# Weight transfers of 8 blocks in place of 4 in a hybrid encoder block on 8 cores

**Profiler page.** One profiled execution on the slowest core, in us unless ns is written; L12 is line 12 of the kernel. 1 busy time (PEld: TensorE's weight loads), 2 busy tenths in 40 slices (PEclk: granted clock), 3 DMA queues, 4 the chain that ended last, 5 costly groups with the idle time before them and its releaser, 6 DMA issues.

```text
span 158.7 us, 2640 instructions; the slowest of 8 cores (156.9 to 158.7 us)
## 1 busy us (share of the span) xinstructions
PE 149.0 (94%) x710; PEld 122.0 (77%) x710; DVE 129.1 (81%) x154; ACT 117.6 (74%) x151; POOL 10.3 (6%) x26
## 2 busy tenths in 40 slices
PE   6999999999999999999999999999999999999920
PEld 6768887888888887888888888867888888887810
DVE  0677885957999899999976896989798899996961
ACT  3387574879896877889697787899588998855541
POOL 4472004000000000000000000000000000000030
PEclk9999999999999999999999999999999999999996
DMA  4999999999999999999999999999999999995003
GB/s 127 240 306 336 333 304 374 328 337 349 330 355 326 345 351 328 349 339 293 308 349 326 335 363 332 357 337 332 347 344 338 336 339 340 286 313 172 5 0 132
DMA packets 9661, 47.77 MB, mean 301 GB/s; under 512 B 1072, under 2 KB 1456, under 8 KB 5808
## 3 DMA queue, kind: packets, MB, share of 16 engines
q1 hardware_dynamic: 9504, 47.35, 89.7%
q10 hardware_dynamic: 144, 0.26, 0.4%
HBM read 47.09 MB, written 0.52 MB: 300 GB/s over the span
## 4 chain that ended last, share of the span: by engine, by line
PE 86%; DMA 4%; DVE 3%; ACT 2%; issue 1%; SPq 1%; DVEq 0%; ACTq 0%
PE bank L802 70%; DMA raw<-weights 4%; PE bank L817 3%; PE bank L853 3%; PE bank L850 3%; PE bank L859 3%; DVE w_lo L542 2%; ACT w_hi L425 1%; PE bank L886 1%; PE bank L895 1%; PE bank L884 1%; PE bank L915 1%; PE bank L933 1%; PE bank L904 0%; ACT mixer L523 0%
## 5 line engine op out<-in xcount | busy, mean ns | idle before, releaser
L542 DVE TENSOR_TENSOR w_lo<-raw,w_hi 128x1024 fp32r<-128x1024 f32 (+2 forms) x79 | 104.4, 1351 | 17.2 <-ACT w_hi L425 16.2
L425 ACT ACTIVATE w_hi<-raw 128x1024 fp32r<-128x1024 f32 (+2 forms) x79 | 88.7, 1151 | 24.1 <-DMA raw<-weights 18.9
L802 PE MATMUL bank<-w_lo,xt_hi 128*128 128x512 f32 x104 | 31.9, 396 | 0.9 <-DVE w_lo L542 0.4
L802 PE MATMUL bank<-w_hi,xt_hi 128*128 128x512 f32 x104 | 32.5, 403 | 0.1
L802 PE MATMUL bank<-w_hi,xt_lo 128*128 128x512 f32 x104 | 31.3, 391 | 0.0
L802 PEld LDWEIGHTS bank<-w_lo,xt_hi 128*128 128x128 f32 x104 | 19.1, 188 | 6.8 <-issue 3.1
L802 PEld LDWEIGHTS bank<-w_hi,xt_lo 128*128 128x128 f32 x104 | 19.5, 188 | 4.3
L802 PEld LDWEIGHTS bank<-w_hi,xt_hi 128*128 128x128 f32 x104 | 18.5, 189 | 3.9 <-issue 0.7
L802 PE MATMUL bank<-w_lo,left_hi 128*128 128x512 f32 x64 | 19.5, 394 | 0.3 <-DVE w_lo L542 0.3
L802 PE MATMUL bank<-w_hi,left_hi 128*128 128x512 f32 x64 | 19.3, 394 | 0.0
L802 PE MATMUL bank<-w_hi,left_lo 128*128 128x512 f32 x64 | 19.2, 392 | 0.0
(11 more groups left out here) (105 smaller groups left out, 104.5 us busy)
## 6 DMA issues: line engine op xcount, KB each, us to landing
raw<-weights SPq DMA_DIRECT2D x30, 1024.0 KB, 20.4
raw<-weights SPq DMA_DIRECT2D x25, 512.0 KB, 15.7
raw<-weights SPq DMA_DIRECT2D x5, 256.0 KB, 7.4
raw<-head SPq DMA_DIRECT2D x1, 480.0 KB, 3.9
pool_map_head_sb<-pool_map_head SPq DMA_DIRECT2D x1, 320.0 KB, 15.6
raw<-x_t_rest SPq DMA_DIRECT2D x1, 256.0 KB, 7.3
out<-mixer SPq DMA_DIRECT2D x2, 128.0 KB, 2.4
out<-mixer ACTq DMA_DIRECT2D x1, 256.0 KB, 2.5
```

Of the source, the lines that this page charges most:

```text
L425: nc.scalar.activation(w_hi[:, in_split(n)], raw[:, in_raw(n, n + 1)], ACT.Copy).then_inc(w_hi_ready, 1)
L542: nc.vector.tensor_tensor(w_lo[:, in_split(n)], raw[:, in_raw(n, n + 1)], w_hi[:, in_split(n)].bitcast(F32), ALU.subtract).then_inc(w_lo_r ...
L802: done = nc.tensor.matmul(target(p), stationary, moving, start=first and i == 0, stop=last and i == 3 * p.nk - 1)
```

**Starting point.**

| | before |
|---|---|
| time, median of 3 | 160.61 us (160.6 to 161.53) |
| time of the profiled execution | 160.67 us |
| its span on the slowest core | 158.7 us (the 8 cores: 156.9 to 158.7) |
| TensorE busy | 149.0 us (94%) |
| VectorE busy | 129.1 us (81%) |
| ScalarE busy | 117.6 us (74%) |
| granted TensorE clock, mean of each core | 0.985 to 0.994 |
| DMA | 47.77 MB, mean 301 GB/s |
| weight transfers | 30 of 1024 KB, 25 of 512 KB, 5 of 256 KB |
| ScalarE idle before a weight split, released by a transfer | 18.9 us in 25 waits |

**Task.**

```python
def short_gated_conv(h, gate_b, gate_c, conv_w):
    z = gate_c * h
    zp = jnp.pad(z, ((0, 0), (CONV_K - 1, 0), (0, 0)))
    conv = conv_w[0] * zp[:, 0:s] + conv_w[1] * zp[:, 1:s + 1] + conv_w[2] * zp[:, 2:s + 2]
    return gate_b * conv

def reference(x, ...):
    xn = rmsnorm(x, norm_mix_g)
    proj = xn @ w_in                                   # 1024 x 2048: h, gate_b, gate_c, v, 512 each
    y_conv = short_gated_conv(h, gate_b, gate_c, conv_w)
    y_pool = multiscale_causal_pool(v, pool_w, pool_scale)   # trailing means over 2, 4, 8, 16 frames
    x = x + concatenate([y_conv, y_pool]) @ w_out      # 1024 x 1024
    xn = rmsnorm(x, norm_mlp_g)
    hid = square(relu(xn @ w_ff1))                     # 1024 x 4096
    x = x + hid @ w_ff2                                # 4096 x 1024
    return rmsnorm(x, norm_final_g)
```

**Change tried.** Transfers of the stream from block 48 to 151 carry 8 blocks instead of 4 (2 in blocks 136 to 151). Blocks 152 to 155 are one transfer of 4, and the last 20 blocks come in pairs; before, the last 40 did. Early in the stream, the first two of the three remaining h pieces are one transfer of 4 blocks, and the last h piece goes with the first gate c piece in one of 6. Pieces, products and rings stay. The order of the stream stays.

```diff
 TRANSFER_BLOCKS = 4
-SHORT_TRANSFERS = 5 * KB
+LONG_TRANSFERS = range(48, 152)
+SHORT_TRANSFERS = 20
...
-    out = [range(n, n + 1) for n in range(B_END + 1)]
-    first = B_END + 1
+    out = [range(n, n + 1) for n in range(V_END + 1)]
+    out += [range(V_END + 1, V_END + 3), range(V_END + 3, H_END + 2)]
+    first = H_END + 2
     while first < len(PIECES):
-        size = TRANSFER_BLOCKS if BLOCKS - START[first] > SHORT_TRANSFERS else PIECES[first].nk
+        size = 2 * TRANSFER_BLOCKS if START[first] in LONG_TRANSFERS else TRANSFER_BLOCKS
+        if BLOCKS - START[first] <= SHORT_TRANSFERS:
+            size = PIECES[first].nk
...
-            for n in range(V_HALF + 1, V_END + 2):
-                load(n)
-            for n in range(V_END + 2, H_END + 2):
-                load(n)
+            for t in range(V_HALF + 1, TRANSFER_OF[H_END + 1] + 1):
+                load(t)
             sp.dma_start(pool_map_head[:, :], map_in).then_inc(pool_map_landed, 16)
-            for t in range(H_END + 2, len(TRANSFERS)):
+            for t in range(TRANSFER_OF[H_END + 1] + 1, len(TRANSFERS)):
                 load(t)
```

**Forecast.** From 27 us on, TensorE and the 16 DMA engines were taken to be both full. A 1.9 us TensorE pause less about 0.6 us for larger packets and early landings gave 161.9 us, range 160.1 to 164.0.

**Outcome.** Change in run time: +1.7%.

The changed kernel takes 163.75 us in the median of five executions (162.35 to 163.9), the kernel before 160.61 us beside it (160.55 to 161.53). The ratio is 1.0172, with a 95% interval of 1.0133 to 1.021: slower by 1.7%, some 2.8 us by the ratio and 3.1 us by the medians. The profiled execution of the changed kernel took 162.64 us, its slowest core spans 160.7 us (159.1 to 160.7 over the cores), and that of before took 160.67 us with a span of 158.7 us.

A forecast was written before the change was run, and what follows sets the result against it.

The forecast's parts named there:

- the 0.6 us set against the pause: Credit of about 0.6 us against TensorE's 1.9 us, for fewer, larger packets and transfers that land a little early.
- the early h and c transfers: Early in the stream: TensorE takes 1.1 us per block there against 0.77 for the transfer, so they cost nothing.
- one pause for all cores: Around 110 us the forecast priced a single TensorE pause, 1.9 us, with no separate figure per core.
- What bounds the kernel, and how it gets slower: From 27 us on TensorE and the DMA engines are both full; the first pair is released 3.1 us later.
- The pause: Around 110 us: slack 1.2 us against a delay of 3.1 us, so TensorE stands 1.9 us and never regains it.
- The tail: End of the stream: the last 20 blocks still come in pairs, so the tail should be no longer.
- The sum: Whole kernel: a 1.9 us pause less about 0.6 us of credit, giving 161.9 us, 1.3 us slower than before.
- The strongest way to the other side: 16 KB packets lift all cores' rate by 3% or so; the stream ends 4 us earlier, time 159.3 us.

**Why the prediction was wrong in its size.**

The kernel was forecast at 161.9 us, 1.3 us slower than before, in a range of 160.1 to 164.0. It took 163.75 us: slower, as forecast, and inside the range, but by 2.8 us by the ratio, more than twice the forecast.

The main cause of the slowdown: a transfer of 8 blocks releases its first block about 3 us later than one of 4, and late in the stream, at blocks 112 to 151, TensorE had less slack than that (1.3 us at block 112, in the mean of the cores), so it stood. With every long transfer cut in two, and still issued together, the kernel took 160.38 us against 160.83 us (ratio 0.9977), against 1.0172 as changed. With long transfers only up to block 111, eight of the thirteen, it took 160.74 us against 160.50 us (ratio 1.0025); that the rest lies with the five late ones follows by difference only.

- **The step that failed: the 0.6 us set against the pause.** The forecast took them off for larger packets and for transfers that land early. From 60 to 140 us the eight cores moved 334 to 336 GB/s before and 337 to 340 after, 1.1% more in the mean; cut in two it was 335 to 339, so only half of even that goes with the longer rows. The stretches up to block 145 show no gain at all, and at most the 0.4 us by which the tail became shorter can be put to this credit. The Trainium skill (Perfetto Trace Analysis, "DMA Optimizations") says that batching, for example from 2 KB to 4 or 8 KB, can improve throughput much; this stream already went in rows of 4 and 8 KB, and from 8 to 16 KB the traces show that 1.1%, in one execution of each. The same section says that splitting a transfer may let some of the work start sooner, and that the whole may then be done sooner where the transfer engines are generally idle; here they were full, and with the transfers cut in two the first piece still became usable 2.9 us earlier on core 7 and the kernel was back at 0.9977 of before.
- **A second step that failed: the early h and c transfers, forecast to cost nothing.** They cost 0.5 us: TensorE's first transposes after the in-projections moved from 43.17 to 43.7 us, and stood at 43.20 with that part undone. The argument was that TensorE takes 1.1 us a block there and the stream 0.77. But the delay arises in the h blocks themselves, between 15 us (15.0 before, 15.1 after) and 25 us (25.1 and 25.6): the argument compared two rates and left out how soon the first h block was wanted after it landed, and the first split of the late h pieces starts at 18.6 instead of 17.0 us. Which step behind that split hands the delay on to TensorE was not isolated.
- **A third: one pause for all cores.** The forecast priced the pause of one core, and the time is that of the slowest. The stretch of blocks 104 to 119 took 12.3 to 14.0 us by core, where most took 11.4 before. Over its five executions the changed kernel's cores span 159.95 us in the mean and the slowest 161.3; the kernel before, in 28 executions on other chips, 157.9 and 158.7. So the mean core lost 2.1 us and the slowest 2.6.
- **What bounds the kernel, and how it gets slower.** Forecast: TensorE and the transfer engines both full, the first piece of a transfer 3.1 us later, a pause of TensorE that it can't win back. This held: at block 112 the work behind the split starts 2.8 us later than before in the mean of the cores, and 2.7 us later than with the transfers cut in two.
- **The pause.** Forecast: slack of 1.2 us, pause of 1.9 us. The stretches with the two pauses grew by 1.66 + 0.30 = 1.96 us. That this is so close is partly luck. The slack was worked out at 113 us, for block 128, and the pause came one chunk earlier, at block 112, where ScalarE's two squares (1.4 us) stand between the split and the activations. There the slack was 1.3 us in the mean of the cores, but 0.2 to 2.1 by core, and measured from TensorE's own progress the block was 2.2 us later, not 3.1, as TensorE came 0.6 us late itself; that makes 0.9 us of pause, and smaller waits behind it and at block 144 the rest. With the squares moved ahead of the wait, blocks 104 to 119 took 11.8 us instead of 13.2, but the time stayed at 1.0133 of before, since the last long transfer (block 144) was then late on its own: one late transfer hides another.
- **The tail, forecast no longer than before.** It became shorter, 21.85 against 22.28 us, in all four kernels here that have transfers of 4 or 8 up to block 155 and TensorE at full speed, since TensorE no longer met small waits there. Whether the longer transfers or a TensorE that comes later made them go is not shown.
- **The sum.** Forecast +1.3 us; the products end 2.1 us later in the mean of the profiled cores (0.54 + 0.02 + 1.66 + 0.30 - 0.43), as the spans of all executions say, too. By the same spans the slowest core adds 0.5 us, which leaves some 0.2 us of the 2.8 open.
- **The strongest way to the other side,** a rate 3% higher that covers the lateness, did not come: it was 1.1%.

**What to carry to other kernels.**

In this stream, whose transfer engines were always full, the size of a transfer set when its first part could be used, and that lateness was paid wherever the slack between landing and first use was smaller. In a kernel like it, look for the tightest place in the whole stretch, with all that the splitting engine does between the wait and the result, and not for a typical one; look on every core, as the slack at one place ran from 0.2 to 2.1 us over the eight, and the time is that of the slowest. Long transfers may well stand early in such a stream, where slack is left, as the kernel with them only up to block 111 shows (1.0025). And a pause that is taken away by moving work of one engine can come back at the next late transfer: with the squares moved ahead, 1.4 us were gained at block 112 and 1.1 us lost again at blocks 120 to 145.

**What was not expected of the hardware.**

- Rows of 16 KB instead of 8 KB moved 337 to 340 GB/s against 334 to 336 from 60 to 140 us, over the eight cores of one execution each: doubling the transfer bought 1.1% of rate, and no time.
- Issuing in steps of 8 blocks into a ring of 32 did not starve the transfer engines: with both halves issued together the same stretch shows 335 to 339 GB/s at full DMA share, and the time was 0.9977 of before.
